# Smaller staging slots for W_in, and its loads interleaved with stage 1, in a hybrid encoder layer

### What does this kernel compute?

```python
# x (32, 2048, 1024) float32; W_in (1024, 2560); W_out (1024, 1024)
h = rms_norm(x, pre_g)
p = einsum('bsd,de->bse', h, w_in)
u_a, v_a, g_a, z_b, g_b = split(p, [512, 1024, 1536, 2048])
a = spatial_gating(gelu(u_a), gelu(v_a), w_s, b_s, ln_g, ln_b) * silu(g_a)
b = fourier_mix(z_b, w_f, b_f) * silu(g_b)
y = einsum('bse,ed->bsd', concatenate([a, b]), w_out)
x = x + rms_norm(y, post_g)
# spatial_gating: layer norm of v, a 128x128 mix of positions per head and chunk, times u
# fourier_mix: real part of a 2-D DFT (sequence, 128 channels of a group), then a 128x128 linear map
```

### Which lines change?

The seven staging slots of 1024 columns (of which 512 were used) become fifteen of 512. The function that loaded and cast a column group is split into `win_load` and `win_cast`. The fourth x tile is loaded ahead of W_in into a buffer of its own, `xbuf[3]`. z and v are loaded at the start; v is cast after stage 1 of block 0. u, gb and ga are loaded and cast after z and v of block 0 and stage 1 of block 1 have been emitted.

```diff
-        stg = [sgf[:, i * 1024:(i + 1) * 1024] for i in range(4)] + [guf[:, i * 1024:(i + 1) * 1024] for i in range(1, 4)]
-        st_ring = Ring(7)
+        stg = [sgf[:, i * 512:(i + 1) * 512] for i in range(8)] + [guf[:, i * 512:(i + 1) * 512] for i in range(1, 8)]
+        st_ring = Ring(15)
...
-        def win_group(c0, cw, tag):
-            e_ = None
+        def win_load(c0, tag):
+            lst = []
             for k in range(8):
                 s_, w_ = st_ring.acquire()
-                e_ld_ = dma_load(stg[s_][:, 0:cw], win_h[k * 128:(k + 1) * 128, c0:c0 + cw], waits=[w_], sem=st_sems[s_])
+                e_ld_ = dma_load(stg[s_], win_h[k * 128:(k + 1) * 128, c0:c0 + 512], waits=[w_], sem=st_sems[s_])
+                lst.append((s_, e_ld_))
+            win_pending[tag] = (c0, lst)
+
+        def win_cast(tag):
+            c0, lst = win_pending.pop(tag)
+            e_ = None
+            for k, (s_, e_ld_) in enumerate(lst):
                 e_ = S.emit("dve", lambda h, k=k, s_=s_: h.tensor_scalar(
...
         def s1_load(n):
-            if n >= n_units:
+            if n >= n_units or n in s1_state:
                 return
...
-            xs_ring.release(s, [e_cv])
+            if s < 3:
+                xs_ring.release(s, [e_cv])
+            else:
+                wo_state["last"] = e_cv
             s1_load(n + 3)
...
         for n_ in range(3):
             s1_load(n_)
-        win_group(1536, 512, "z")
+        s1_state[3] = (3, dma_load(xbuf[3][:], x_h[0, 3 * 128:4 * 128, :], sem="dxs3"))
+        win_load(1536, "z")
+        win_cast("z")
+        win_load(512, "v")
         for st_, n_ in (("a", 0), ("a", 1), ("b", 0), ("a", 2), ("b", 1), ("c", 0), ("a", 3), ("b", 2), ("c", 1), ("b", 3), ("c", 2), ("c", 3)):
             {"a": s1a, "b": s1b, "c": s1c}[st_](n_)
-        win_group(512, 512, "v")
-        win_group(0, 512, "u")
-        win_group(2048, 512, "gb")
-        win_group(1024, 512, "ga")
+        win_cast("v")
...
                 for ti in range(8):
                     t0[ti]()
                     for st_, n_ in sch1.get(ti, ()):
                         STG[st_](n_)
+                for c0_, tg_ in ((0, "u"), (2048, "gb"), (1024, "ga")):
+                    win_load(c0_, tg_)
+                    win_cast(tg_)
                 t1 = s2_tasks(0, 1)
                 for ti in range(8):
                     t1[ti]()
```

More of the change, by code:

```diff
@@ L203, in build_program @@
         sgf = sgbT[:].rearrange("p a b -> p (a b)").bitcast(F32)
-        stg = [sgf[:, i * 1024:(i + 1) * 1024] for i in range(4)] + [guf[:, i * 1024:(i + 1) * 1024] for i in range(1, 4)]
-        st_ring = Ring(7)
-        st_sems = [f"di{i}" for i in range(7)]
+        stg = [sgf[:, i * 512:(i + 1) * 512] for i in range(8)] + [guf[:, i * 512:(i + 1) * 512] for i in range(1, 8)]
+        st_ring = Ring(15)
+        st_sems = [f"di{i}" for i in range(15)]
         stg_last = []
-        def win_group(c0, cw, tag):
-            e_ = None
+        win_pending = {}
+        def win_load(c0, tag):
+            lst = []
             for k in range(8):
                 s_, w_ = st_ring.acquire()
-                e_ld_ = dma_load(stg[s_][:, 0:cw], win_h[k * 128:(k + 1) * 128, c0:c0 + cw], waits=[w_], sem=st_sems[s_])
+                e_ld_ = dma_load(stg[s_], win_h[k * 128:(k + 1) * 128, c0:c0 + 512], waits=[w_], sem=st_sems[s_])
[5 more added lines that the diff above has]
+            for k, (s_, e_ld_) in enumerate(lst):
                 e_ = S.emit("dve", lambda h, k=k, s_=s_: h.tensor_scalar(
-                    out=wi[:, k, c0:c0 + cw], in0=stg[s_][:, 0:cw], scalar1=preg[:, k:k + 1], scalar2=None, op0=ALU.mult),
+                    out=wi[:, k, c0:c0 + 512], in0=stg[s_], scalar1=preg[:, k:k + 1], scalar2=None, op0=ALU.mult),
                     waits=[e_ld_, e_cols[0]], sem=True)
```

### What did one profiled run look like?

One profiled execution on the slowest core, in us unless ns is written; L12 is line 12 of the kernel. 1 busy time (PEld: TensorE's weight loads), 2 busy tenths in 40 slices (PEclk: granted clock), 3 DMA queues, 4 the chain that ended last, 5 costly groups with the idle time before them and its releaser, 6 DMA issues.

```text
span 1053.1 us, 14066 instructions; the slowest of 8 cores (1044.9 to 1053.1 us)
## 1 busy us (share of the span) xinstructions
PE 958.1 (91%) x5394; PEld 510.6 (48%) x5394; DVE 495.9 (47%) x813; ACT 465.1 (44%) x877; POOL 272.2 (26%) x584
## 2 busy tenths in 40 slices
PE   2359969989999999999999999998999999998994
PEld 1124434448444544447544444457544445447642
DVE  2342322438575334337675325227676334227674
ACT  3233546641335556461235656552234655541231
POOL 1011212320343232220243222230243323210143
PEclk8669989999999999999999999999999999999998
DMA  6950344210685212110586121210387120000386
GB/s 198 266 176 19 101 144 136 81 40 1 221 294 177 68 40 64 58 41 1 170 285 225 60 62 42 63 56 2 141 296 244 40 80 21 1 1 1 106 302 232
DMA packets 36211, 119.92 MB, mean 114 GB/s; under 512 B 4656, under 2 KB 4784, under 8 KB 36016
## 3 DMA queue, kind: packets, MB, share of 16 engines
q1 hardware_dynamic: 26928, 85.46, 26.5%
q0 software_dynamic: 9216, 33.56, 8.0%
HBM read 85.45 MB, written 33.55 MB: 113 GB/s over the span
## 4 chain that ended last, share of the span: by engine, by line
PE 83%; DMA 7%; DVE 4%; ACT 3%; issue 1%; SPq 1%; POOL 1%; DVEq 0%; ACTq 0%
PE p_pM L357 81%; DMA s_guT<-w_in 3%; PE p_pT L335 2%; DMA s_xbuf<-w_out 2%; DMA s_sgbT<-w_in 1%; ACT s_hT L346 1%; DVE p_pM L455 1%; DVE s_guT L457 1%; SPq L171 1%; ACT s_sga L429 1%; DMA s_vnG<-x 1%; DVE s_xb L320 1%; ACT s_xb L313 0%; DMA s_xbuf<-x 0%; DMA out<-s_vnG 0%
## 5 line engine op out<-in xcount | busy, mean ns | idle before, releaser
L357 PE MATMUL p_pM<-s_hT,s_wi 128*128 128x512 bf16 x1536 | 341.0, 379 | 0.0
L357 PE MATMUL p_pM<-s_wi,s_hT 128*128 128x512 bf16 x1024 | 234.4, 388 | 15.1 <-ACT s_hT L346 15.1
L357 PEld LDWEIGHTS p_pM<-s_hT,s_wi 128*128 128x128 bf16 x1536 | 148.5, 98 | 171.0
L357 PEld LDWEIGHTS p_pM<-s_wi,s_hT 128*128 128x128 bf16 x1024 | 107.7, 107 | 129.9 <-ACT s_hT L346 17.5
L592 ACT ACTIVATE s_gv<-p_pM 128x512 f32<-128x512 f32 x128 | 75.2, 593 | 178.6 <-PE p_pM L357 178.6
L455 DVE SCALAR_TENSOR_TENSOR p_pM<-p_pM,s_cols,s_cst 128x512 f32<-128x512 f32 x64 | 48.2, 753 | 193.8 <-PE p_pM L357 193.8
L357 PE MATMUL p_pM<-s_wo,s_guT 128*128 128x512 bf16 x512 | 121.0, 379 | 0.0
L357 PE MATMUL p_pM<-s_wo,s_sgbT 128*128 128x512 bf16 x512 | 120.9, 379 | 0.0
L596 DVE TENSOR_TENSOR s_z_sb<-p_pM,s_postg 128x512 f32<-128x512 f32 x128 | 82.4, 686 | 76.2 <-ACT s_gv L592 76.2
L431 POOL TENSOR_TENSOR s_guT<-s_guT,s_sga 128x512 bf16<-128x512 bf16 x64 | 73.6, 1152 | 162.5 <-ACT s_sga L429 162.5
L320 DVE TENSOR_SCALAR s_xb<-s_xbuf,s_stt 128x1024 bf16<-128x1024 f32 x64 | 48.0, 753 | 102.0 <-POOL s_stt L318 95.8
(11 more groups left out here) (50 smaller groups left out, 830.5 us busy)
## 6 DMA issues: line engine op xcount, KB each, us to landing
s_xbuf<-x SPq DMA_DIRECT2D x64, 512.0 KB, 3.9
s_vnG<-x SPq DMA_DIRECT2D x64, 512.0 KB, 5.4
out<-s_vnG POOLq DMA_DIRECT2D x64, 512.0 KB, 5.3
s_sgbT<-w_in SPq DMA_DIRECT2D x24, 256.0 KB, 5.7
s_guT<-w_in SPq DMA_DIRECT2D x16, 256.0 KB, 5.3
s_xbuf<-w_out SPq DMA_DIRECT2D x8, 512.0 KB, 4.4
s_DA<-da SPq DMA_DIRECT2D x1, 2064.0 KB, 14.7
s_postg<-postg_bc SPq DMA_DIRECT2D x1, 512.0 KB, 15.5
```

What stands on the lines that cost most here:

```text
L357: e = S.emit("pe", lambda h, oap=oap, lhsT=lhsT, rhs=rhs, st=st, sp_=sp_: h.matmul(oap, lhsT=lhsT, rhs=rhs, start=st, stop=sp_), waits=(li ...
```

### How fast was the old version?

| what | value |
|---|---|
| time, median of 2 runs | 1055.83 us (1055.58 to 1056.08) |
| the profiled execution: its time | 1055.06 us |
| the profiled execution: span of its slowest core | 1053.1 us (cores: 1044.9 to 1053.1) |
| TensorE busy with matmuls | 958.1 us, 91% |
| VectorE busy | 495.9 us, 47% |
| ScalarE busy | 465.1 us, 44% |
| GpSimd busy | 272.2 us, 26% |
| mean DMA rate | 114 GB/s |
| W_in loads | 40 of 256 KB, median 5.3 to 5.7 us from issue to landing |
| granted TensorE clock, mean | 0.960 of full speed on the slowest core |

### What was predicted before the run?

The prediction took TensorE waiting for VectorE to bound the first 120 us of 1055.83 us. Removing the 23 us stall, less a new wait before gb (start near 101 to 85 us) and 2 us for clock, gave 1042 us, range 1033 to 1051.

### Did it help?

Run time went down by 1.5%.

The changed kernel takes 0.9849 of the time before, 95% interval [0.9832, 0.9866]: about 16 us less than 1055.5 us.

A forecast was written before the change was run, and what follows sets the result against it.

The forecast's parts named there:

- The net of 14 us: Whole kernel: some 14 us gained, after 2 us for a lower clock, giving 1042 us.
- The start costs about 1 us: Start of the kernel: z products begin about 1 us later, because the load queue is fuller.
- The stall goes: Stage 1, before the fifth x tile's transposes: TensorE's idle time of 23 us disappears.
- the half-block runs at the higher clock: Second half-block of stage 1: runs at a higher clock than the 0.76 of 60 to 80 us.
- Part is given back by a new wait: Before the gb products: weight casts end near 81 us, so TensorE stands from about 79 to 85 us.
- 2 us for the clock behind the new wait: After the stall before the gb products: a lower clock costs 2 us.
- Later stages only shift: Stages after the first 120 us: they move earlier, with no other gain or loss.
- The rival: First stage: 24 loads 1.6 us apart, casts end at 100 us, 20 us stall, 1062 us; no separate chance given.

### Why was the prediction right?

The forecast was 1042 us, faster but by less than 2%. The measured ratio 0.9849 makes 1039.5 us of 1055.5. The mechanism was right: a stall ahead of the fifth x tile goes, and a shorter one ahead of the gb products comes. The net of 14 us was some 2 us short of the 16 measured, and two of the terms were off by amounts that nearly cancelled.

**The main cause: an x tile's cast stood behind 24 weight casts that nothing needed yet.** VectorE's stream held 32 weight casts ahead of the fifth x tile's cast, 8 of v and 24 of u, gb and ga, each tied to a transfer. They ended at 60 to 63 us, depending on the core, and TensorE stood 22 to 24 us for that tile; after the change it goes straight on. On core 0 before, GpSimd had the tile's scale, the last input of its cast, ready at 38.5 us, and the cast began at 61.38 us, right behind the last weight cast (a line of GpSimd, then two of VectorE):

```profile
37.73 0.78 POOL L318 TENSOR_TENSOR s_stt<-s_stt,s_cols 128x1 f32<-128x1 f32 x1
...
60.98 0.49 DVE L214 TENSOR_SCALAR s_wi<-s_guT,s_cols 128x512 bf16<-128x512 f32 x1 [0.22 <-DMA s_guT<-w_in]
61.38 1.41 DVE L320 TENSOR_SCALAR s_xb<-s_xbuf,s_stt 128x1024 bf16<-128x1024 f32 x2
```

With only the order of the u, gb and ga groups changed, and the seven slots and late loads kept, the stall fell to 1.5 to 3.4 us and the kernel took 0.9874 of the time: 13.3 of 16 us. With only the fifteen slots and the early loads of v and the fourth tile, the stall was still 15 to 16 us and the ratio 0.9944. The Trainium skill, "TensorE: Matmul & The Clock Gate", section "Architectural detail: the array is 16× 32×32, not 1× 128×128", says "ACT/DVE are strict FIFO". This trace agrees for VectorE (DVE): the cast stood 22.9 us with its inputs ready.

**The start costs about 1 us.** The forecast had the z products start 1 us later, for a fuller queue of loads at the start. Over cores 0 to 5 they started at 33.5 us on average instead of 32.4: 1.1 us. With the order alone changed, and so the old loads at the start, it was 32.5 us; with the early loads alone, 33.2 us. So it goes with the early loads; whether the fourth x tile or the early v loads cost it wasn't tried.

**The stall goes, and the half-block runs at the higher clock.** This was forecast without a figure for the clock. On core 0 the stretch from the fifth tile's transposes to block 1's products took 13.6 us (42.36 to 56.00) instead of 15.7 us (62.19 to 77.93). The eight matmuls behind the transposes took 1.89 us at a granted clock of 1.00, where they took 3.62 us right after the 22.76 us of idle time, at a granted clock of 0.52 (62 to 67 us), about the 1.2 GHz level. So 2.1 us came back beside the idle time. The lines before, on core 0:

```profile
62.19 1.03 PE L335 MATMUL p_pT<-s_ident,s_xb 128*128 128x128 bf16 x8 [22.76 <-DVE s_xb L320]
63.02 3.62 PE L357 MATMUL p_pM<-s_wi,s_hT 128*128 128x512 bf16 x8
...
77.93 14.00 PE L357 MATMUL p_pM<-s_wi,s_hT 128*128 128x512 bf16 x64 [1.12 <-ACT s_hT L346]
```

**Part is given back by a new wait.** The 24 loads stand in the queue behind an x tile that waits for the eighth tile's cast, and VectorE casts them ahead of the normalisations of block 1. The steps were: the eighth tile's cast at 54 to 56 us, the casts' end near 81 us, TensorE standing from about 79 to 85 us. On core 0 they are 53.4 us, 81.1 us, and 76.9 to 84.2 us. The end near 81 was partly luck: the casts were to begin at 63 us and come 0.8 us apart, and on core 0 they began at 60.2 us and came 0.89 us apart. Over cores 0 to 5 the wait began at 75.5 to 76.9 us, not 79, and was 3.4 to 7.3 us, 5.2 on average. That its cause is in the main the normalisations behind the casts was also shown: with the gb and ga casts put behind them the last cast ended about as late (80.4 us on core 0), and the wait fell to 1.8 to 3.0 us and the time from 0.985 to 0.980 of before. With the u loads issued before z and v of block 0 the last cast started at 70.4 us instead of 77.9 (mean of cores 0 to 5), at most 0.35 us of wait was left, and the time was 0.9775 of before, 1031 us.

**The term that was a little off is the net.** The forecast took gb from 101 to 85 us, a gain of 16, less 2 us for the clock behind the new wait. On average over cores 0 to 5 gb started at 81.5 us; before it was at 99.1 us (the u products began at 92.1 us and take 7.07 us). That is a gain of 17.6 us. The forecast's 101 us came from the slowest core, core 7, and its 85 us was late for the average core: the last casts started between 76.0 and 80.6 us, depending on the core, where one figure near 81 was forecast. The 2 us for the clock behind the wait held on four of the six cores: gb and ga of block 0 took 15.7 to 16.2 us on cores 0, 1, 2 and 4, where 64 matmuls at full clock take 14.00. On cores 3 and 5, whose wait was 3.4 us, they took 14.5 us, 0.39 of it idle, at a granted clock of 1.00: nearly nothing was lost there. But on cores 1, 3 and 5 the 64 matmuls of block 1 ahead of the wait had taken 15.4 to 15.7 us (granted clock 0.89 on core 3 from 54 to 70 us), against 14.00 on the others, and no term of the forecast stood for that.

**Later stages only shift: true of the average, not of each core.** From the start of gb (17.6 us earlier) to the first matmul of the DFT (205.6 instead of 222.9 us, 17.4 earlier) nearly nothing is lost on average, and the spans are 16.5 us shorter. Core 0 lost 4.1 us between them (98.8 to 220.2 us before, 84.2 to 209.6 after): 1.7 us behind the new wait and 1.6 us later, both in longer busy time, and 0.8 us more idle time. The later part lies near 125 us, where a transpose waited 2.4 us instead of 0.3 and the next product 3.5 instead of 4.8 us. There ScalarE itself waits, 8.5 us instead of 6.4, for the first transfer of W_out, which was issued behind the DFT matrix, with the copy of a transposed tile behind it. Core 5 won 5.5 us in the same stretch; its wait for W_out fell from 10.6 to 5.6 us.

**The rival.** That the 24 loads would come 1.6 us apart, for all cores load them while x streams in, and take the kernel to 1062 us, didn't happen. On core 0 the first cast started at 60.2 us and the last near 80.6, 0.89 us apart (20.4 / 23), against 0.8 us before; over cores 0 to 5 they came 0.83 to 0.89 us apart.

### What carries over to other kernels?

On VectorE here, an instruction that waited for a transfer held up everything behind it in its stream. So put such casts behind the work that another engine needs next, and issue their transfers ahead of it. Then look at what the casts stand in front of at their new place: here the same 24 casts came to stand ahead of four normalisations, and issuing 8 of their 24 loads earlier was worth another 7 to 8 us (0.9849 to 0.9775). More slots and earlier loads alone gained 5.9 us, as the casts stayed in front.

### What wasn't expected of the hardware

One change gave quite different gains on different cores: 8.8 us on core 0 and 24.1 us on core 5 by the span in the two profiled executions, with the same program. Before, cores 0 to 5 came to the DFT at 220.2 to 226.4 us; after, cores 0, 2 and 4 came to it at 208.7 to 209.6 us and cores 1, 3 and 5 at 200.7 to 202.9 us; with the u loads issued earlier all eight lay between 198.2 and 201.6 us. Part of it is the wait before gb (6.5 to 7.3 us on cores 0, 2 and 4, 3.4 to 4.1 us on 1, 3 and 5).

The traces show where the two groups part. The 24 weight casts came 0.83 to 0.89 us apart on all six cores, so the pace of the transfers isn't it; they began at 59.2 to 60.2 us on cores 0, 2 and 4 and at 55.9 to 56.9 us on 1, 3 and 5. Some 1.9 of these 3.4 us lie in the eighth tile's cast, which releases the loads (52.9 against 51.0 us on average), and the z products had already started 1.2 us apart (34.2 against 32.9 us). The other 1.5 us lie between that cast and the first weight. Why the cores differ there wasn't tried.
